# A 17-matrix transformer stack on one core: 512-column matmuls for the upper weight part, and products of ones in PE's pauses

### What does this kernel compute?

```python
# first block, 16 meta tokens put before the 256
mix = mixer(rms_norm(h, pre_mix_norm), w_in, conv_a_w, conv_b_w, ..., w_out)   # two gated convolutions
h = h + rms_norm(mix, post_mix_norm)
ff = swiglu(rms_norm(h, pre_ffn_norm), w_gate, w_up, w_down)                   # silu(x@gate) * (x@up) @ down, 1024->2816->1024
h = h + rms_norm(ff, post_ffn_norm)                                            # meta tokens dropped
# second block, layer 0: stick-breaking and sliding-window attention; layer 1: latent attention (MLA)
x = x + even_mixer(rmsnorm(x, attn_norm[0]), even_w_in, ..., even_w_out)
x = x + swiglu_2(rmsnorm(x, ffn_norm[0]), ffn_w_gate[0], ffn_w_up[0], ffn_w_down[0])
x = x + mla_mixer(rmsnorm(x, attn_norm[1]), mla_w_down, mla_w_uq, mla_w_ukv, mla_w_o)
x = x + swiglu_2(rmsnorm(x, ffn_norm[1]), ...)
out = rmsnorm(x, final_norm)
```

### Which lines change?

`mm2` takes the place of `mm3` in the stages of `WIDE`: `gu0`, `gu1`, `gu2`, `eout`, `down1`, `down2`, `mo`. The buffers are laid out anew so that the upper and the lower activation part of a block `k` lie side by side, 512 columns (in `x0` now 8 blocks of 2 x 256, but for the stage `in`, which keeps 272). One matmul multiplies the upper weights by all 512 and fills the whole bank: products with the upper part in its left half, with the lower part in its right half. The lower weights by the upper activations, 256 columns, are added into the left half. The two halves are then added outside PE: in gate/up ACT copies the right half to `tmp` (`half`) and DVE adds (`added`) before `scaled`; the bank is free from `added` on. In the other wide stages DVE adds the left half to `res`, does the `join` of the tile before, and adds the right half. `out`, `down0`, `in`, `ein`, `mdown`, `uq`, `ukv` and the attentions keep `mm3`. `spin` issues matmuls of a 128x128 block of ones by 256 columns of ones into bank 5, whose result nothing reads: 12, 13 and 16 around `stat_sum` and `stat_rows` after `out`, 9, 13 and 16 after `down0`, 10 before `uq`, 12 before the MLA scores.

```diff
-        x0h = sb("x0h", [P, KT, TM], F32R)
-        x0l = sb("x0l", [P, KT, TM], F32R)
-        x1h = sb("x1h", [P, KT, T], F32R)
-        x1l = sb("x1l", [P, KT, T], F32R)
+        x0f = sb("x0", [P, 2 * KT * TM], F32R)
+        x1f = sb("x1", [P, 2 * KT * T], F32R)
+        xi = x0f[:, :].rearrange("p (k a t) -> p k a t", a=2, t=TM)
+        x0, x1 = (w_[:, 0:2 * KT * T].rearrange("p (k a t) -> p k a t", a=2, t=T) for w_ in (x0f, x1f))
+        x0h, x0l, x1h, x1l = x0[:, :, 0], x0[:, :, 1], x1[:, :, 0], x1[:, :, 1]
         HW_ = FT * T
-        arh = sb("arh", [P, HW_], F32R)
-        arl = sb("arl", [P, HW_], F32R)
+        arf = sb("ar", [P, 2 * HW_], F32R)
+        arh, arl = arf[:, 0:HW_], arf[:, HW_:2 * HW_]
...
+        WIDE = ("gu0", "gu1", "gu2", "eout", "down1", "down2", "mo")
...
+        def halves(t):
+            return bank[t % 4][:, 0:T], bank[t % 4][:, T:2 * T]
...
+            def mm2(o, w, x, first, last):
+                if not first:
+                    pe.matmul(o[:, 0:T], w[1], x[:, 0], start=False, stop=False, skip_group_check=True)
+                ins = pe.matmul(o[:, 0:2 * T], w[0], x, start=first, stop=last, skip_group_check=True)
+                if first:
+                    ins = pe.matmul(o[:, 0:T], w[1], x[:, 0], start=False, stop=False, skip_group_check=True)
+                return ins
+            spin_x = oner[:, :].unsqueeze(1).broadcast_to([P, NB, P])
+            def spin(n, o):
+                for _ in range(n):
+                    pe.matmul(o, oner[:, :], spin_x, start=False, stop=False, skip_group_check=True)
...
-                        ins = mm3(acc(t + j, n), wt((s + j) % R, k * P),
-                                  (x[0][:, k, c0:c0 + n], x[1][:, k, c0:c0 + n]), k == 0, k == KT - 1)
+                        if stage in WIDE:
+                            ins = mm2(acc(t + j, 2 * T), wt((s + j) % R, k * P), x[:, k], k == 0, k == KT - 1)
+                        else:
+                            ins = mm3(acc(t + j, n), wt((s + j) % R, k * P),
+                                      (x[:, k, 0, c0:c0 + n], x[:, k, 1, c0:c0 + n]), k == 0, k == KT - 1)
...
-                        pe.wait_ge(g("g1_done" if j % 2 == 0 else "u1_done"), FT * f + 2 * i + j // 2 - 1)
-                    tile8(s0 + 4 * i + j, (s0 + j) % R, t0 + j, x)
+                        pe.wait_ge(g("halves_added"), 4 * i + (2 * FT * f + j - 3))
+                    tile8(s0 + 4 * i + j, (s0 + j) % R, t0 + j, x, wide=f"gu{f}" in WIDE)
...
+            pe.wait_ge(g("mats_done"), 2)
+            spin(12, bank[5][:, 0:T])
             stat_sum(0)
+            spin(13, bank[5][:, 0:T])
             stat_rows(0)
-            gate_up(0, (x0h, x0l), x_ready(0), (g("sq_done"), SQ0["y0"] + 8), 1)
+            spin(16, bank[5][:, 0:T])
+            gate_up(0, x0, x_ready(0), (g("sq_done"), SQ0["y0"] + 8), 1)
             down_stage(0)
+            spin(9, bank[5][:, 0:T])
             stat_sum(2)
+            spin(13, bank[5][:, 0:T])
             stat_rows(2)
-            X = (x0h, x0l)
+            spin(16, bank[5][:, 0:T])
+            X = x0
...
+            spin(10, bank[5][:, 0:T])
             pe.wait_ge(g("cl_done"), 5)
             pe.wait_ge(g("kr_in"), 1)
...
+            spin(12, bank[5][:, 0:T])
             pe.wait_ge(g("qn_lo"), KT)
             pe.wait_ge(g("rp_lo"), 5)
...
+                def half(i, j):
+                    act.wait_ge(prod, 4 * i + (e0 + j + 1))
+                    act.copy(tmp[j], halves(TILE0[f"gu{f}"] + j)[1]).then_inc(g("half_copied"), 1)
                 def body(i):
                     loop_hi(i, 3)
+                    half(i, 0)
                     loop_hi(i, 4)
                     if isinstance(i, int) and i == 0:
                         factor(n, rB[:, 0:T])
+                    half(i, 1)
+                    loop_hi(i, 5)
                     silu(i, 0)
-                    loop_hi(i, 5)
+                    half(i, 2)
+                    loop_hi(i, 6)
                     hidden(i, 0)
+                    half(i, 3)
                     silu(i, 1)
-                    loop_hi(i, 6)
                     hidden(i, 1)
...
-                v.tensor_tensor(res[:, m, :], res[:, m, :], acc_bank(ph, m), ALU.add).then_inc(g("res_done"), 1)
+                a_, b_ = halves(TILE0[PHASE[ph]] + m)
+                v.tensor_tensor(res[:, m, :], res[:, m, :], a_, ALU.add).then_inc(own, 1)
+                n = tick()
                 if m:
                     join(ph, m - 1)
+                v.wait_ge(own, n)
+                v.tensor_tensor(res[:, m, :], res[:, m, :], b_, ALU.add).then_inc(g("res_done"), 1)
                 if m == KT - 1:
                     join(ph, m)
...
-                def scaled(i, j):
+                def added(i, j):
                     kk = j // 2
                     J = 2 * i + (FT * f + kk)
-                    v.wait_ge(prod, 4 * i + (e0 + j + 1))
                     if not (isinstance(J, int) and J < 2):
                         v.wait_ge(g("silu_done") if j % 2 == 0 else g("sw_done"), J - 1)
-                    v.tensor_tensor((g1, u1)[j % 2][kk], bank[(t0 + j) % 4][:, 0:T], rB[:, 0:T],
+                    v.wait_ge(g("half_copied"), 4 * i + (2 * FT * f + j + 1))
+                    v.tensor_tensor((g1, u1)[j % 2][kk], bank[(t0 + j) % 4][:, 0:T], tmp[j], ALU.add).then_inc(g("halves_added"), 1)
+                def scaled(i, j):
+                    kk = j // 2
+                    v.wait_ge(g("halves_added"), 4 * i + (2 * FT * f + j + 1))
+                    v.tensor_tensor((g1, u1)[j % 2][kk], (g1, u1)[j % 2][kk], rB[:, 0:T],
                                     ALU.mult).then_inc(g("g1_done") if j % 2 == 0 else g("u1_done"), 1)
...
                 def body(i):
                     loop_lo(i, 3)
                     if isinstance(i, int) and i == 0:
                         variance(n)
+                        added(i, 0)
                         loop_lo(i, 4)
                         v.wait_ge(g("rB_done"), n + 2)
-                        scaled(i, 0)
                     else:
-                        scaled(i, 0)
+                        added(i, 0)
                         loop_lo(i, 4)
+                    scaled(i, 0)
+                    added(i, 1)
+                    loop_lo(i, 5)
                     scaled(i, 1)
-                    loop_lo(i, 5)
+                    product(i, 0)
+                    added(i, 2)
+                    loop_lo(i, 6)
                     scaled(i, 2)
-                    product(i, 0)
-                    loop_lo(i, 6)
+                    hidden_lo(i, 0)
+                    added(i, 3)
                     scaled(i, 3)
-                    hidden_lo(i, 0)
                     product(i, 1)
                     hidden_lo(i, 1)
```

More of the change, by code:

```diff
@@ L190, in build @@
         MQ, MK, MQR, MKR = 0, 8 * T, 16 * T, 20 * T
-        x0hf, x0lf = (w_[:, :, :].rearrange("p k t -> p (k t)") for w_ in (x0h, x0l))
-        x1hf, x1lf = (w_[:, :, :].rearrange("p k t -> p (k t)") for w_ in (x1h, x1l))
         va_ = [un[:, TM * j:TM * (j + 1)] for j in range(8)]
@@ L504, in square_sum, with tile8 @@
                 return add
-            def tile8(s, r, t, x, n=T, c0=0):
+            def tile8(s, r, t, x, n=T, c0=0, wide=False):
                 pe.wait_ge(lo_done, s + 1)
                 for k in range(KT):
-                    ins = mm3(acc(t, n), wt(r, k * P), (x[0][:, k, c0:c0 + n], x[1][:, k, c0:c0 + n]),
-                              k == 0, k == KT - 1)
+                    if wide:
+                        ins = mm2(acc(t, 2 * T), wt(r, k * P), x[:, k], k == 0, k == KT - 1)
+                    else:
+                        ins = mm3(acc(t, n), wt(r, k * P), (x[:, k, 0, c0:c0 + n], x[:, k, 1, c0:c0 + n]),
+                                  k == 0, k == KT - 1)
                 ins.then_inc(prod, 1)
@@ L585, in taps @@
                 ins.then_inc(g("taps_done"), 1)
-            kt_outer("in", (x0h, x0l), lambda k: pe.wait_ge(g("xt_lo"), k + 1), TM, 0,
+            kt_outer("in", xi, lambda k: pe.wait_ge(g("xt_lo"), k + 1), TM, 0,
                      (g("res_copied"), 4))
@@ L602, in _ @@
                 if j >= 16:
-                    tile8(j, j % R, j, (x0h, x0l), T, META)
+                    tile8(j, j % R, j, xi, T, META)
                 else:
-                    tile8(j, j % R, j, (x0h, x0l), TM, 0)
+                    tile8(j, j % R, j, xi, TM, 0)
                 if j in TAP_STEP:
@@ L962, in _ @@
             square_stage(4, X, lambda k: pe.wait_ge(g("o_lo"), KT + k + 1), (g("pt_lo"), NH + MH))
-            gate_up(2, (x1h, x1l), x_ready(4), (g("res_done"), 8 * 5), SUM_I["x4"])
+            gate_up(2, x1, x_ready(4), (g("res_done"), 8 * 5), SUM_I["x4"])
             down_stage(2)
@@ L1177, in x_hi @@
                 act.wait_ge(g("x_turned"), k + 1)
-                act.activation(x0h[:, k, :], bank[k][:, 0:TM], ACT.Copy, scale=col("pre_mix_norm", k)).then_inc(g("xt_hi"), 1)
```

(9 more changed lines are left out.)

32 lines of the change are left out of this document (17 added, 15 removed).

### Where does the old version spend its time?

One profiled execution on the slowest core, in us unless ns is written; L12 is line 12 of the kernel. 1 busy time (PEld: TensorE's weight loads), 2 busy tenths in 40 slices (PEclk: granted clock), 3 DMA queues, 4 the chain that ended last, 5 costly groups with the idle time before them and its releaser, 6 DMA issues. The chain is left out here.

```text
span 1022.4 us, 20304 instructions
## 1 busy us (share of the span) xinstructions
PE 946.6 (93%) x7615; PEld 926.1 (91%) x7615; DVE 673.4 (66%) x1298; ACT 511.8 (50%) x951; POOL 59.4 (6%) x53
## 2 busy tenths in 40 slices
PE   6999879999999899658999999999789999999997
PEld 5999879999999799657999999999677999999997
DVE  4999465676665556656757666556889657666552
ACT  4662364554444355646544454445377535454443
POOL 1058101000000010000000000000000000000000
PEclk9999789999999899778999999999979999999999
DMA  8333433766656456200646665665330346666661
GB/s 231 115 114 103 124 104 114 201 188 191 184 170 192 124 156 195 73 1 1 186 144 193 198 185 172 191 193 145 100 102 2 107 142 200 191 184 174 184 185 54
DMA packets 275318, 148.56 MB, mean 145 GB/s; under 512 B 5961, under 2 KB 273210, under 8 KB 275258
## 3 DMA queue, kind: packets, MB, share of 16 engines
q1 hardware_dynamic: 274330, 146.02, 49.6%
q0 software_dynamic: 608, 1.52, 0.5%
q10 hardware_dynamic: 320, 0.20, 0.1%
HBM read 146.39 MB, written 1.06 MB: 144 GB/s over the span
## 5 line engine op out<-in xcount | busy, mean ns | idle before, releaser
L460 PE MATMUL bank<-x0h,whi 128*128 128x256 f32 (+1 forms) x1080 | 310.8, 288 | 10.1 <-DVE x0l L1477 4.8
L461 PE MATMUL bank<-x0l,whi 128*128 128x256 f32 (+1 forms) x1080 | 308.7, 286 | 0.0
L462 PE MATMUL bank<-x0h,wlo 128*128 128x256 f32 (+1 forms) x1080 | 308.4, 286 | 0.0
L1453 DVE TENSOR_TENSOR wlo<-raw,whi 128x1024 fp32r<-128x1024 f32 (+3 forms) x184 | 204.2, 1121 | 90.2 <-ACT whi L1061 89.9
L460 PEld LDWEIGHTS bank<-x0h,whi 128*128 128x128 f32 x1080 | 208.2, 193 | 12.9 <-ACT sq L1075 5.1
L1061 ACT CAST whi<-raw 128x1024 fp32r<-128x1024 f32 (+3 forms) x184 | 174.9, 961 | 81.3 <-PE bank L462 81.2
L462 PEld LDWEIGHTS bank<-x0h,wlo 128*128 128x128 f32 x1080 | 208.2, 193 | 0.0
L461 PEld LDWEIGHTS bank<-x0l,whi 128*128 128x128 f32 x1080 | 207.2, 192 | 0.0
L1581 DVE TENSOR_TENSOR wlo<-raw,whi 128x1024 fp32r<-128x1024 f32 x108 | 132.1, 1223 | 65.3 <-ACT whi L1143 64.5
L460 PE MATMUL bank<-x1h,whi 128*128 128x256 f32 x532 | 155.0, 291 | 16.4 <-DVE un L2032 6.1
L461 PE MATMUL bank<-x1l,whi 128*128 128x256 f32 x532 | 152.8, 287 | 0.0
(11 more groups left out here) (241 smaller groups left out, 1292.0 us busy)
## 6 DMA issues: line engine op xcount, KB each, us to landing
raw<-in_ffn_w_gate SPq DMA_DIRECT2D x44, 512.0 KB, 4.0
raw<-in_ffn_w_up SPq DMA_DIRECT2D x44, 512.0 KB, 4.1
raw<-in_ffn_w_down SPq DMA_DIRECT2D x32, 448.0 KB, 4.4
raw<-in_w_gate SPq DMA_DIRECT2D x22, 512.0 KB, 4.0
raw<-in_w_up SPq DMA_DIRECT2D x22, 512.0 KB, 4.2
raw<-in_w_in SPq DMA_DIRECT2D x20, 512.0 KB, 3.9
raw<-in_even_w_in SPq DMA_DIRECT2D x18, 512.0 KB, 4.6
raw<-in_ffn_w_down SPq DMA_DIRECT2D x16, 512.0 KB, 4.5
```

The source lines that it names most:

```text
L460: pe.matmul(o, w[0], x[0], start=first, stop=False, skip_group_check=True)
L461: pe.matmul(o, w[0], x[1], start=False, stop=False, skip_group_check=True)
L462: return pe.matmul(o, w[1], x[0], start=False, stop=last, skip_group_check=True)
L1453: ins = v.tensor_tensor(l_, x, h_.bitcast(F32), ALU.subtract)
```

### What were the times without the change?

| | us |
|---|---|
| median of 3 runs (lowest, highest) | 1022.23 (1021.93, 1024.06) |
| profiled execution, its own time | 1024.74 |
| profiled execution, span of its instructions | 1022.4 |
| mean granted TensorE clock | 0.961 |

### Faster or slower?

Run time went down by 2.2%.

| | before | after |
|---|---|---|
| median of 4 runs, us (range) | 1022.85 (1021.93 to 1024.06) | 998.72 (997.7 to 999.94) |
| profiled execution, its own time | 1024.74 | 999.42 |
| span of its instructions | 1022.4 | 997.6 |
| mean granted clock | 0.961 | 0.979 |

The ratio is 0.9775, with a 95% interval of 0.9759 to 0.9791: faster by 2.25%. The forecast was 996 us, in a range of 978 to 1017.

What follows compares the result with a forecast made beforehand. PE was taken as the bound in gate/up, down and square products: number of matmuls times their spacing. Terms -17.0 + 0.7 + 0.7 - 1.8 - 2.1 - 5.9 - 1.0 = -26.4 from 1022.23 gave 995.8, forecast 996 us, range 978 to 1017.

Steps and rivals of the forecast that it cites:

- 1536 wide blocks: Gate/up, `eout`, `mo`, `down1`, `down2`: two matmuls in place of three per weight block; 17.0 us gained.
- narrow stages on `x0`: `ein` and `mdown`: the new layout costs 1.5 ns for each of 456 matmuls; 0.7 us lost, bounds 0 and 0.7.
- tail after `down2`: After `down2` the output waits for the second add and the sum of squares now ahead of it; 0.7 us lost.
- start of the gate/up stages: The 1.00 us bank wait goes, weight-part waits grow; 0.6 us a stage, 1.8 gained, bounds 0 and 5.4.
- post-norms: Ones in PE's pauses hold the clock before `gu0` and `ein`; 2.1 and 5.9 us gained, bounds 0 and 8.0 together.
- latent stages: Ones before `uq` and the MLA scores hold the clock; 1.0 us gained, bounds 4 gained and 1.4 lost.
- parts 3 and 4: Gate/up starts, 1.8 us gained, and products of ones, 2.1, 5.9 and 1.0 gained; their bounds gave 989 to 1005.
- case (c): Wide blocks: 13.3 ns extra per matmul whatever its length, 346.7 ns a block, 17.0 us gained; chance 0.50.
- By columns: Wide blocks: extra grows with columns, 512 take twice 120 ns; 3.5 us lost there, 1016.3 us total; chance 0.21.
- long ones free: Wide blocks: the 512-column matmul carries no extra, 333.3 ns a block; 37.5 us gained, 975.3 us total; chance 0.18.
- Evacuation at no cost: Gate/up: the extra ACT copy and DVE add hide behind PE; DVE busy 9.2 of 11.1 us per iteration.
- The rival on the slower side: Gate/up: two-hop evacuation makes PE wait in each of 33 iterations, slower from 0.8 us on; 1036 us at 1.2; chance 0.04.

Runs made afterwards that it cites:

- p1_spacing: Probe outside the kernel: streams of 64 matmuls of one length (128 to 512 columns), then 512 and 256 alternating, nothing else running; 227.4 ns for 512 columns, 120.2 for 256.
- e1_no_ones: Kernel after without its eight `spin` lines, so without any products of ones; 1006.72 us, ratio 0.9859.
- e3_three_narrow: Kernel after with each 512-column matmul issued as two of 256 into the two halves of the bank; 1013.19 us, ratio 0.9919.
- e2_ones_only: Kernel before with only the products of ones added, in the same eight places; 1009.98 us, ratio 0.9893.
- e10_last_ones: Kernel after keeping, at the post-norms, only the 16 products of ones right before the real products; latent ones stay; 998.19 us, ratio 0.9773.
- e6_postnorm_ones: Kernel after without the 10 and 12 products of ones of the latent stages; 1001.43 us, ratio 0.9794.
- e7_grouped: Kernel after with a slot's eight 512-column matmuls issued before its eight 256-column ones in the wide tiles; 999.18 us, ratio 0.9772.
- e9_grouped_shift: Kernel after with both long matmuls of a slot first and 64 unused columns ahead of `x0`; 999.89 us, ratio 0.9783.
- e8_shift: Kernel after with 64 unused columns ahead of `x0`; 998.96 us, ratio 0.9776.
- p2_order: Probe outside the kernel: the same 768 columns in other orders and with activation columns shifted by 16 or 64; 346.7 to 353.3 ns per 768 columns.

### Why was the prediction right, and where it was not?

| term | forecast | by the traces |
|---|---|---|
| 1536 wide blocks | -17.0 | -11.2 |
| narrow stages on `x0` | +0.7 | +0.8 |
| tail after `down2` | +0.7 | +0.8 |
| start of the gate/up stages | -1.8 | -1.7 |
| post-norms | -2.1 - 5.9 | -2.0 - 5.6 |
| latent stages | -1.0 | -2.8 |
| window attention | 0 | -3.0 |
| sum | -26.4 | -24.7 |

The last column is worked out from starts in the two traces; it misses the span's -24.8 by 0.1. The median fell by 24.1, from 1022.85 to 998.72. The forecast's range for its own case ends too low: parts 3 and 4 at their bad bounds (+1.8, +8.0 and +2.4) give 1008, not 1005.

**The wide matmuls: mechanism right, size off.** The additive extra of case (c) is what `p1_spacing` shows, 13.5 ns at 256 columns and 14.1 at 512. The step that failed is "226.7 + 120 = 346.7 ns": it adds two prices that each hold in a stream of equal lengths. Alternating, the pair costs 353.3 ns in the probe and 352.3 on average in the `down` stages; in the gate/up stages every other tile costs the forecast's 347 and the ones between 352, a mean of 349.5. So the gain was 768 x 5.4 = 4.1 for the blocks that read `x0` (354.9, three times 118.3, to 349.5), 416 x 10.5 = 4.4 for `gu2` and `eout` (360 to 349.5) and 352 x 7.7 = 2.7 in the `down` stages: 11.2 us. As a check, the rest of `gu0`, `gu1`, `gu2`, `eout`, `mo` and the two `down` stages are 12.9 us shorter in the stage table, which is 11.2 and the 1.7 of the gate/up starts. Why the sequence has two rhythms, and what sets a tile in one of them, is open; order and place each change it in the probe, and in the kernel place alone doesn't decide it (`e1_no_ones` beside after).

The Trainium skill ("TensorE: Matmul & The Clock Gate", Back-to-back issue gap) gives, for what it calls an isolated matmul, N/2.4 + 2.5 ns: 109 and 216 ns for 256 and 512 columns. By that rule, an estimate, a matmul less in each of 1536 blocks would gain 3.8 us. The runs disagree: 120.2 and 227.4 ns in streams of one length, and 1.4% of the time for the long matmul by `e3_three_narrow`.

**The rivals on the long matmul.** By columns and long ones free are both excluded by `p1_spacing`, where each is 13 to 14 ns away from the row at 512 columns. Nothing is wrong with having given them 0.39 together: the trace of before had no row beyond 272 columns.

**Evacuation at no cost: right.** PE is busy for 70.00 of 70.00 us with DVE at 0.83, the figure forecast (9.2 of 11.1). The rival on the slower side needed 0.8 us of wait in every iteration; there is none. The tail is 2.9 us in place of 2.1, for the reason given. The timeline of after shows the second add and the second sum of squares in it:

```profile
986.90 0.39 PE L480 MATMUL bank<-ar,whi 128*128 128x512 f32 x1
987.33 0.42 DVE L1539 TENSOR_TENSOR res<-res,bank 128x256 f32<-128x256 f32 x1 [6.67 <-PE bank L480]
987.66 0.42 DVE L1515 TENSOR_TENSOR ssq<-ssq,sq 128x256 f32<-128x256 f32 x1
988.00 0.41 DVE L1544 TENSOR_TENSOR res<-res,bank 128x256 f32<-128x256 f32 x1
...
989.77 0.61 PE L549 MATMUL bank<-onec,ssq 128*128 128x1 f32 x4 [2.48 <-DVE ssq L1515]
```

**Start of gate/up: right.** The replay gave waits of 0.25 and 0.95 us; the trace has 0.17 and 1.09, on the parts named. The gain is 1.81 - 1.26 = 0.55 a stage. The upper bound of 5.4 was never near: a wait taken away at the head of a queue moved to the next late thing.

**Ones at the post-norms: right,** in size and in mechanism. Added to the kernel before they gain 1.9 + 5.7 = 7.6 us there (`e2_ones_only`), against 8.0 in the forecast; taken from the kernel after they lose 9.4 (`e1_no_ones`). What the forecast took for granted, that the clock must be held through all three holes, is not so (`e10_last_ones`).

**Latent stages: the mechanism was right, the size depends on the execution.** The scores do come later, by 1.3 us (41.5 to 42.9 after `stat_sum` of `q`), and the stretch behind them is 4.1 shorter (40.3 to 36.2), with no half clock in it. But without these ones the stretch has been anything from 79.2 to 81.8 us, so the -2.8 is the most that they were seen to be worth.

**What no term had: the window attention, -3.0 us.** The same instructions run there in all kernels. Its windows before and after:

```profile
417.00:477.60 60.60, 39.53 (x251) 34.53 (x252) 40.60 (x130) 37.27 (x104) 0.00 (x0) 0.75 0.01 2
```

```profile
407.20:464.80 57.60, 36.57 (x251) 31.55 (x252) 40.47 (x130) 37.33 (x104) 0.00 (x0) 0.83 0.01 1
```

DVE and ACT have the same work; PE's is 3 us longer where its clock is lower. Over the traces, one execution each, the stretch is 60.6 (before, `e2_ones_only`, `e3_three_narrow`: all without the long matmul), 60.2 (`e6_postnorm_ones`, `e7_grouped`, `e9_grouped_shift`) or 57.5 to 57.8 (after, `e1_no_ones`, `e8_shift`, `e10_last_ones`). The seven kernels with the long matmul fall on both sides, four and three, and neither the ones nor the order sorts them. The granted clock does: over this stretch it is 0.83, 0.83, 0.80 and 0.80 in the four short ones, 0.78 in the three of 60.2 and 0.75 in the three of 60.6. My reading is that in this stage PE pauses often, and that stretches of half clock fall on its work in one execution and into its pauses in another. It rests on the clock column and on this grouping; no run was made for it, and whether the shorter stages ahead made the good case likelier is open. Whatever its cause, it made up for half of the 5.8 us that the wide matmuls fell short. That the total came so near is in part luck: 3.0 us of it no term of the forecast had.

No version tried beats the kernel after: `e7_grouped`, `e8_shift`, `e9_grouped_shift` and `e10_last_ones` all lie within its interval.

### What carries over to other kernels?

Where PE's stream has no gap, price a change of matmul shape by the spacing of the very sequence that will be issued, not by adding the prices of its members: here the members alone promised 347.6 ns a block and the sequence cost 349.5 on average in one stage and 352.3 in another. Fewer and longer matmuls pay one fixed extra (13 to 14 ns here) less for each one saved, and the engines that take the results must have the room for it, DVE 0.83 busy in this case. Where a pause ahead of a dense stage costs the clock, fill it with matmuls where PE would wait anyway; filling its end alone gave all of the gain here but 1.3 us by the trace.

### What did the runs show of the hardware that was not expected?

- Alternating 512 and 256 columns cost 353.3 ns a pair, 5.7 more than the two alone. The same alternation with its activation columns 64 further on cost 346.7, and 16 further on 349.0 (`p2_order`). With rows 272 columns apart 256 columns took 118.3 ns in place of 120.2, as `x0h` did before the change. In the kernel the shift gave nothing (`e8_shift`), and grouping by length some 3 ns a block, in the `down` stages alone (`e7_grouped`).
- In the kernel the alternation has two rhythms, 347 and 352 to 353 ns a pair, which the probe shows too. In gate/up they took turns tile by tile, and the same tile had one in after and the other in `e1_no_ones`.
- Sixteen products of ones took 3.06 us, of which some 2 at a granted clock of 0.50, and the clock was 1.00 at the product right behind them; in the other pause, after 2.99 us of ones, it came back 1.6 us later (`e10_last_ones`).
- The window attention, in which PE often pauses, took 57.5 to 57.8 us in four traces (mean granted clock 0.80 to 0.83) and 60.2 to 60.6 in six (0.75 to 0.78), in kernels that issue the same instructions in it.
